# Triangular inverse of the two chunk stages: 128x128 levels replaced by paired 64x64 blocks and one joining level

**Profiler page.** How to read it: one execution, slowest core, us unless ns; L and a number is a source line. 1 busy time by engine, 2 the same in 40 slices (tenths; PEclk the granted TensorE clock), 3 DMA queues, 4 the chain that set the end, 5 groups by cost and what they waited for, 6 DMA issues and landing times. The chain is left out here.

```text
span 3966.1 us, 42606 instructions
## 1 busy us (share of the span) xinstructions
PE 3408.0 (86%) x15600; PEld 2567.8 (65%) x15600; DVE 1943.8 (49%) x2713; ACT 1135.9 (29%) x1542; POOL 34.4 (1%) x48
## 2 busy tenths in 40 slices
PE   3686999988989888998799887896998978789987
PEld 2573988646877675886588665434886763368866
DVE  5748555456634662554522333445444224554443
ACT  0223222114332333112333223233333133333322
POOL 0000000000000000000000000000000000000000
PEclk7897999979999998888899998988999988889989
DMA  4630000025633231000233313102332231023321
GB/s 146 183 114 0 1 0 0 6 76 172 221 89 88 59 82 30 1 1 1 73 97 95 84 44 75 37 0 64 95 95 80 58 76 37 18 64 98 95 80 58
DMA packets 447030, 267.37 MB, mean 67 GB/s; under 512 B 18211, under 2 KB 439866, under 8 KB 446522
## 3 DMA queue, kind: packets, MB, share of 16 engines
q1 hardware_dynamic: 446906, 265.73, 23.0%
HBM read 263.61 MB, written 2.10 MB: 67 GB/s over the span
## 5 line engine op out<-in xcount | busy, mean ns | idle before, releaser
L661 PE MATMUL ps<-rounded,rounded 128*128 128x512 f32 x3040 | 1216.5, 400 | 244.7 <-DVE rounded L721 213.2
L662 PE MATMUL ps<-rounded,rounded 128*128 128x512 f32 x3040 | 1202.7, 396 | 0.0
L663 PE MATMUL ps<-rounded,rounded 128*128 128x512 f32 x3040 | 1201.2, 395 | 0.0
L661 PEld LDWEIGHTS ps<-rounded,rounded 128*128 128x128 f32 x3040 | 583.0, 192 | 399.5 <-DVE rounded L552 169.9
L552 DVE TENSOR_TENSOR rounded<-area,rounded 128x1024 fp32r<-128x1024 f32 (+1 forms) x356 | 456.1, 1294 | 454.2 <-ACT rounded L548 447.6
L663 PEld LDWEIGHTS ps<-rounded,rounded 128*128 128x128 f32 x3040 | 582.7, 192 | 124.2
L662 PEld LDWEIGHTS ps<-rounded,rounded 128*128 128x128 f32 x3040 | 584.6, 192 | 117.6
L548 ACT CAST rounded<-area 128x1024 fp32r<-128x1024 f32 (+1 forms) x356 | 386.4, 1104 | 703.7 <-DMA area<-in_w_down_dram 166.1
L1359 DVE TENSOR_TENSOR area<-ps,const 128x512 f32<-128x512 f32 x144 | 98.6, 690 | 170.7 <-PE ps L1312 170.5
L827 DVE TENSOR_TENSOR area<-stats,ps 128x512 f32 (+1 forms) x88 | 60.5, 688 | 248.0 <-ACT stats L815 178.4
L1312 PE MATMUL ps<-area 128*128 128x128 f32 x1152 | 156.3, 282 | 0.8
(11 more groups left out here) (391 smaller groups left out, 3401.0 us busy)
## 6 DMA issues: line engine op xcount, KB each, us to landing
area<-in_ffn_w_in_dram SPq DMA_DIRECT2D x88, 512.0 KB, 3.8
area<-in_w_up_dram SPq DMA_DIRECT2D x88, 512.0 KB, 3.8
area<-in_ada_w_dram SPq DMA_DIRECT2D x16, 1536.0 KB, 7.8
area<-in_ffn_w_out_dram SPq DMA_DIRECT2D x32, 704.0 KB, 4.6
area<-in_w_down_dram SPq DMA_DIRECT2D x32, 704.0 KB, 4.6
area<-in_ada_w_dram SPq DMA_DIRECT2D x16, 1024.0 KB, 6.7
area<-in_gdn_w_in_dram SPq DMA_DIRECT2D x32, 512.0 KB, 4.1
area<-in_w_in_dram SPq DMA_DIRECT2D x26, 512.0 KB, 3.9
```

Of the source, the lines that this page charges most:

```text
L661: nc.tensor.matmul(bank, w_high[:, s, k], high[r], start=start, stop=False)
L662: nc.tensor.matmul(bank, w_high[:, s, k], low[r], start=False, stop=False)
L663: last = nc.tensor.matmul(bank, w_low[:, s, k], high[r], start=False, stop=stop)
```

**Timings so far.**

| what | value |
|---|---|
| time, median of 3 runs (lowest to highest) | 3965.62 us (3965.52 to 3967.2) |
| profiled execution: span from first to last instruction | 3966.1 us |
| mean granted TensorE clock over the span | 0.907 |
| PE busy | 3408.0 us (86%), 15600 instructions |
| weight loads (PEld) busy | 2567.8 us (65%) |
| DVE (VectorE) busy | 1943.8 us (49%) |
| ACT (ScalarE) busy | 1135.9 us (29%) |

**Task.**

```python
# RWKV-7 mixer, scanned over the tokens
def step(S, inp):
    r_t, k_t, v_t, w_t, a_t, b_t = inp
    sa = jnp.einsum('bhvk,bhk->bhv', S, a_t)
    S = S * w_t[:, :, None, :] + sa[..., None] * b_t[:, :, None, :] + v_t[..., None] * k_t[:, :, None, :]
    return S, jnp.einsum('bhvk,bhk->bhv', S, r_t)

# gated delta rule, in chunks
L = jnp.where(strict, jnp.einsum('bhnid,bhnjd->bhnij', k_beta, k) * decay, 0.0)
tinv = lax.linalg.triangular_solve(eye + L, jnp.broadcast_to(eye, L.shape), left_side=True, lower=True)
u_c = tinv @ v_beta
w_c = tinv @ (k_beta * jnp.exp(gc)[..., None])
...
def step(S, inp):
    q_i, k_i, u_i, w_i, a_i, gl = inp
    v_new = u_i - w_i @ S
    o = q_i @ S + a_i @ v_new
    S = S * gl[..., None, None] + jnp.einsum('bhck,bhcv->bhkv', k_i, v_new)
    return S, o
```

**Modification.** The inverse is now kept for the two 64x64 diagonal blocks alone, both as X (plane 0) and as its transpose (plane 1). Every product of a level becomes two products of 64 rows and 64 columns, at rows 0 to 63 and 64 to 127 of the array. The transposes of X and ScalarE's copies of them go away; instead the second product of a level is made twice, once for X and once for its transpose, and one VectorE operation subtracts both. There are five such levels (2 to 32). A last one joins the two blocks by two 64x64x64 products per head, with ScalarE's copies between and after them; the zero quarter of XT is set once. The seeds' transposes become matmuls with the identity. In both stages the loops over steps are unrolled in the program, and ScalarE copies the output of the step before right after U. The delta stage has the same edits as the RWKV stage shown here.

```diff
 LN_EPS = 1e-5
-LEVELS = (2, 4, 8, 16, 32, 64)
+HALF = 64
+LEVELS = (2, 4, 8, 16, 32)
 def constants():
@@ -48,10 +49,13 @@
         "upper": (i < j) * 1.0,
         "upto": (i <= j) * 1.0,
-        "corner1": ((j % 2 == 1) & (i == j - 1)) * 1.0,
     }
+    at_row, at_col = np.arange(P)[:, None] % HALF, np.arange(HALF)[None, :]
+    parts["halves"] = (at_row == at_col) * 1.0
+    parts["corner1"] = ((at_col % 2 == 1) & (at_row == at_col - 1)) * 1.0
     for b in LEVELS:
-        parts[f"corner{b}"] = (((i // b) % 2 == 1) & (j // b == i // b - 1)) * 1.0
+        parts[f"corner{b}"] = (((at_row // b) % 2 == 1) & (at_col // b == at_row // b - 1)) * 1.0
...
-    XT, X, W = core.slot(4, 2, H, C), place(4, 2048, H, C), place(4, 3072, H, C)
+    XT, X, W = core.slot(4, 2, H, C), place(4, 2048, 2, 2, 4, HALF), place(4, 3072, H, HALF)
...
-        with eng.Fori(0, NC - 1) as c:
-            front(c * 2 + 1, 1, (c * 2, 0, c))
-            front(c * 2 + 2, 0, (c * 2 + 1, 1, c))
-        front(2 * NC - 1, 1, (2 * NC - 2, 0, NC - 1))
+        for n in range(1, 2 * NC):
+            front(n, n % 2, (n - 1, (n - 1) % 2, (n - 1) // 2))
         tail(2 * NC - 1, 1, NC - 1)
...
-                invert_seeds(core, pe, n, G, ident, XT[:, s], *inverse)
+                invert_seeds(core, pe, n, G, X, *inverse)
                 for lev in range(len(LEVELS)):
-                    invert_level(core, pe, n, G, lev, ident, lambda h: gram[s][:, h, 0], X, XT[:, s], W, *inverse)
+                    invert_level(core, pe, n, G, lev, lambda h: gram[s][:, h, 0], X, W, *inverse)
                     if before is not None and lev == 0:
                         u_products(*before)
                     if before is not None and lev == 1:
                         state_and_output(*before)
+                invert_last(core, pe, n, G, lambda h: gram[s][:, h, 0], X, XT[:, s], W, *inverse)
...
-                invert_copies(core, act, n, G, 0, X, XT[:, s], *inverse)
+                invert_copies(core, act, n, G, X, *inverse)
                 if before is not None:
                     u_out(*before)
-                for lev in range(1, len(LEVELS)):
-                    invert_copies(core, act, n, G, lev, X, XT[:, s], *inverse)
-                    if before is not None and lev == 1:
-                        y_out(*before)
+                    y_out(*before)
+                invert_join(core, act, n, G, XT[:, s], W, *inverse)
...
 def bank_of_four(core, b):
-    return core.ps[:, b].rearrange("p (h t) -> p h t", h=4)
-def invert_seeds(core, pe, n, G, ident, XT, seed_sb, x_ps, *rest):
+    return core.ps[:, b, 0:4 * HALF].rearrange("p (h t) -> p h t", h=4)
+def invert_seeds(core, pe, n, G, X, seed_sb, x_ps, *rest):
     for g in range(G):
         pe.wait_ge(seed_sb, n * G + (g + 1))
         for h in range(4):
-            last = core.nc.tensor.transpose(core.ps[:, g, h * C:(h + 1) * C], XT[:, 4 * g + h], ident)
+            for r in (0, HALF):
+                last = core.nc.tensor.matmul(core.ps[r:r + HALF, g, h * HALF:(h + 1) * HALF], X[r:r + HALF, g, 1, h],
+                                             core.const("ident")[r:r + HALF, r:r + HALF], start=True, stop=True)
         last.then_inc(x_ps, 1)
-def invert_level(core, pe, n, G, lev, ident, lower_t, X, XT, W, seed_sb, x_ps, x_sb, w_ps, w_sb, xw_ps, x_new, xt_ps, xt_sb,
-                 xt_last_ps, xt_last):
+def invert_level(core, pe, n, G, lev, lower_t, X, W, seed_sb, x_ps, x_sb, w_ps, w_sb, xw_ps, x_new, *rest):
     nc = core.nc
     nl = len(LEVELS)
     for g in range(G):
         if lev == 0:
             pe.wait_ge(x_sb, n * G + (g + 1))
         else:
-            pe.wait_ge(x_new, n * (G * (nl - 1)) + ((lev - 1) * G + g + 1))
-            for h in range(4):
-                last = nc.tensor.transpose(core.ps[:, 4 + g, h * C:(h + 1) * C], X[:, 4 * g + h], ident)
-            last.then_inc(xt_ps, 1)
+            pe.wait_ge(x_new, n * (G * nl) + ((lev - 1) * G + g + 1))
         for h in range(4):
-            last = nc.tensor.matmul(core.ps[:, g, h * C:(h + 1) * C], lower_t(4 * g + h), X[:, 4 * g + h],
-                                    start=True, stop=True)
+            for r in (0, HALF):
+                last = nc.tensor.matmul(core.ps[r:r + HALF, g, h * HALF:(h + 1) * HALF],
+                                        lower_t(4 * g + h)[r:r + HALF, r:r + HALF], X[r:r + HALF, g, 0, h],
+                                        start=True, stop=True)
         last.then_inc(w_ps, 1)
     for g in range(G):
         pe.wait_ge(w_sb, n * (G * nl) + (lev * G + g + 1))
-        if lev:
-            pe.wait_ge(xt_sb, n * (G * (nl - 1)) + ((lev - 1) * G + g + 1))
         for h in range(4):
-            if lev < nl - 1:
-                last = nc.tensor.matmul(core.ps[:, 2 + g, h * C:(h + 1) * C], XT[:, 4 * g + h], W[:, 4 * g + h],
+            for r in (0, HALF):
+                at = slice(r, r + HALF)
+                nc.tensor.matmul(core.ps[at, 2 + g, h * HALF:(h + 1) * HALF], X[at, g, 1, h], W[at, 4 * g + h],
+                                 start=True, stop=True)
+            for r in (0, HALF):
+                at = slice(r, r + HALF)
+                last = nc.tensor.matmul(core.ps[at, 2 + g, (4 + h) * HALF:(5 + h) * HALF], W[at, 4 * g + h], X[at, g, 1, h],
                                         start=True, stop=True)
-            else:
-                last = nc.tensor.matmul(core.ps[:, 4 + g, h * C:(h + 1) * C], W[:, 4 * g + h], XT[:, 4 * g + h],
-                                        start=True, stop=True)
-        last.then_inc(xw_ps if lev < nl - 1 else xt_last_ps, 1)
-def invert_copies(core, act, n, G, lev, X, XT, seed_sb, x_ps, x_sb, w_ps, w_sb, xw_ps, x_new, xt_ps, xt_sb, *rest):
-    nc = core.nc
+        last.then_inc(xw_ps, 1)
+def invert_last(core, pe, n, G, lower_t, X, XT, W, seed_sb, x_ps, x_sb, w_ps, w_sb, xw_ps, x_new, last_ps, last_sb,
+                xt_last_ps, xt_last):
+    nc = core.nc
+    nl = len(LEVELS)
     for g in range(G):
-        if lev == 0:
-            act.wait_ge(x_ps, n * G + (g + 1))
-            nc.scalar.copy(four(X, g), bank_of_four(core, g)).then_inc(x_sb, 1)
-        else:
-            act.wait_ge(xt_ps, n * (G * (len(LEVELS) - 1)) + ((lev - 1) * G + g + 1))
-            nc.scalar.copy(four(XT, g), bank_of_four(core, 4 + g)).then_inc(xt_sb, 1)
-def invert_start(core, dve, n, G, lower_t, XT, seed_sb, *rest):
-    nc = core.nc
+        pe.wait_ge(x_new, n * (G * nl) + ((nl - 1) * G + g + 1))
+        for h in range(4):
+            last = nc.tensor.matmul(core.ps[HALF:P, g, h * HALF:(h + 1) * HALF], lower_t(4 * g + h)[0:HALF, HALF:P],
+                                    X[0:HALF, g, 0, h], start=True, stop=True)
+        last.then_inc(last_ps, 1)
     for g in range(G):
-        nc.vector.tensor_tensor(four(XT, g), lower_t(g), core.const("corner1").unsqueeze(1).to_broadcast([P, 4, C]), ALU.mult)
+        pe.wait_ge(last_sb, n * G + (g + 1))
+        for h in range(4):
+            last = nc.tensor.matmul(core.ps[0:HALF, 4 + g, h * HALF:(h + 1) * HALF], W[HALF:P, 4 * g + h],
+                                    XT[HALF:P, 4 * g + h, HALF:P], start=True, stop=True)
+        last.then_inc(xt_last_ps, 1)
+def invert_copies(core, act, n, G, X, seed_sb, x_ps, x_sb, *rest):
+    nc = core.nc
+    for g in range(G):
+        act.wait_ge(x_ps, n * G + (g + 1))
+        nc.scalar.copy(X[:, g, 0], bank_of_four(core, g)).then_inc(x_sb, 1)
+def invert_join(core, act, n, G, XT, W, seed_sb, x_ps, x_sb, w_ps, w_sb, xw_ps, x_new, last_ps, last_sb, xt_last_ps, xt_last):
+    nc = core.nc
+    for g in range(G):
+        act.wait_ge(last_ps, n * G + (g + 1))
+        nc.scalar.copy(four(W, g)[HALF:P], bank_of_four(core, g)[HALF:P]).then_inc(last_sb, 1)
+    for g in range(G):
+        act.wait_ge(xt_last_ps, n * G + (g + 1))
+        nc.scalar.mul(four(XT, g)[0:HALF, :, HALF:P], bank_of_four(core, 4 + g)[0:HALF], -1.0).then_inc(xt_last, 1)
+def invert_start(core, dve, n, G, lower_t, X, seed_sb, *rest):
+    nc = core.nc
+    for g in range(G):
+        for r in (0, HALF):
+            at = slice(r, r + HALF)
+            nc.vector.tensor_tensor(X[at, g, 1], lower_t(g)[at, :, at],
+                                    core.const("corner1")[at].unsqueeze(1).to_broadcast([HALF, 4, HALF]), ALU.mult)
     dve.drain()
     for g in range(G):
-        nc.vector.tensor_tensor(four(XT, g), core.const("ident").unsqueeze(1).to_broadcast([P, 4, C]), four(XT, g),
+        nc.vector.tensor_tensor(X[:, g, 1], core.const("halves").unsqueeze(1).to_broadcast([P, 4, HALF]), X[:, g, 1],
                                 ALU.subtract).then_inc(seed_sb, 1)
-def invert_update(core, dve, n, G, lev, X, XT, W, seed_sb, x_ps, x_sb, w_ps, w_sb, xw_ps, x_new, xt_ps, xt_sb, xt_last_ps,
-                  xt_last):
+def invert_update(core, dve, n, G, lev, X, XT, W, seed_sb, x_ps, x_sb, w_ps, w_sb, xw_ps, x_new, *rest):
     nc = core.nc
     nl = len(LEVELS)
     for g in range(G):
```

(49 more changed lines are left out.)

**Estimate beforehand.** The prediction took TensorE to bound both stages: 8.8 us less per inverse, minus 2.8 us for uncovered waits, leaves 6.0 us, 72 us over 12 inverses. It forecast 3894 us, with a range of 3840 to 3985 us.

**Effect.** Change in run time: -1.3%.

The changed kernel takes 3917.82 us (median, 3914.21 to 3921.04) against 3966.41 us before (3965.52 to 3972.07): 48.6 us less. The recorded ratio of the runs is 0.9868 with a 95% interval of 0.9856 to 0.988 (the two medians divide to 0.9878). Forecast were 3894 us, 72 us less; the time lies within the range.

What follows compares the result with a forecast made beforehand.

Steps and rivals of the forecast that it cites:

- TensorE bounded both stages: RWKV and delta stretches: TensorE fills them, busy 336.9 of 345 us and 170.5 of 185 us; VectorE and ScalarE have room.
- The instruction count: TensorE instructions per inverse: 544 instead of 240, as 32 for seeds, 96 for each of five levels, 32 for the join.
- The time of one small instruction: New TensorE products in the inverse: 0.035 us each, so 19 us per inverse, 8.8 us less than before.
- strongest way to be slower: Inverse: quarters do not overlap, pace stays 0.057 us, 31 us per inverse, kernel about 4022 us; slower given 0.16.
- The waits that shorter products uncover: Inverse: masking and a 0.69 us subtraction per level, two ScalarE copies in the join; 2.8 us given back per inverse.
- the ScalarE copy that the forecast named: Joining level: two ScalarE copies in series uncover waits, counted within the 2.8 us per inverse.
- the two terms: Per inverse: 8.8 us less TensorE time and 2.8 us given back for waits, leaving 6.0 us.
- Twelve inverses make 72 us: Whole kernel: 6.0 us saved per inverse, 12 inverses, 72 us in all.
- Nothing outside the two stages moves: Rest of the kernel, outside the RWKV and delta stages: no change in time.

**Why the prediction was right, and where its sum was off.**

**TensorE bounded both stages: right.** Before, it was busy 45.84 of the 47.0 us of an RWKV step and 251.41 of the 274.9 us of the delta stage.

**The instruction count: right.** It was set at 544 instead of 240 per inverse; the whole kernel executes 3648 more, which is 12 x 304.

**The time of one small instruction, estimated at 0.035 us, so 19 us of TensorE per inverse and 8.8 us less than before: right.** In an RWKV step, TensorE's busy time fell from 45.84 to 37.20 us, 8.6 less. From the 27.8 us of before that leaves 19.2 us for 544 instructions, 0.035 each. Inside a group with alternating quarters the pace is even 0.029, against 0.116 before, but the end of each group adds to it (16 instructions take 0.68 us), and the joining level's products stay in one quarter (eight of them take 0.67 us). The smaller product halves the time and the overlap of the quarters halves it again: with the products of one quarter issued in a row, nothing else changed, the pace was 0.058 us and the kernel took 4077 us, 107 us more than before the change. The forecast's strongest way to be slower, products that do not overlap, at 4022 us, was thus a real one. It had the pace right (0.057), but not what came of it: the first step, which has about the same time at half clock as before the change, was only 0.7 us longer (4.7 were forecast per inverse), and the six that followed took 53.6 to 57.0 us instead of 47.0, with 14 to 23 us of each at half clock.

**The waits that shorter products uncover, estimated at 2.8 us per inverse: right in size, not all in place.** TensorE's idle time in a step rose from 1.16 to 3.90 us, 2.7 more. The joining level has 1.06 us of waits, most of it for VectorE's last subtraction (0.35 and 0.54 us) and only 0.17 for the ScalarE copy that the forecast named. The longest single one is the update of the state of the step before, which VectorE does ahead of the masking: TensorE stands idle 1.55 us there, 0.74 before. The forecast did not name it. That it is on the path was shown by moving it behind the masking: a step at full clock fell from 41.1 to 40.2 us. Together the two terms make 5.9 us per step (47.0 to 41.1), where 6.0 were forecast.

**Twelve inverses make 72 us: this step failed, because it held the clock constant.** At 5.9 us each they make 71; measured were 48.6. Most of what is missing is the granted clock, which falls from 2.4 to 1.2 GHz behind the new waits. In the RWKV stage, where every step but the first had run at 1.00 before, 17.1 us of the six middle steps and 13.7 us of the tail ran at half clock: those six steps took 253.6 us instead of 6 x 41.1 = 246.6, and the last step with its tail 58.8 us, where it took 53.2 once the waits were filled. In the delta stage it was 256.5 against 249.7 us. That is 7.0 + 5.6 + 6.8 = 19.4 us. The cause was shown, not only read from the trace: with useless 64x64 products in the waits and the rest as it was, every RWKV step after the first took 41.1 us at a clock of 1.00, and the kernel 3891.45 us against 3964.43, a ratio of 0.9818 instead of 0.9868. In its profiled execution the RWKV stage gained 47.8 us and the delta stage 25.2, 73.0 together: with the clock as it was before, the forecast's 72 come out. With full-size products as filling the ratio was 0.9816. What makes the clock fall was not found in full: with the products of one quarter in a row it stayed at half while TensorE was busy.

The Trainium skill's page TensorE: Matmul & The Clock Gate (A second HAM failure mode: psum-queue depth-cycling) tells of frequent micro-idles of TensorE that make its clock oscillate; this trace agrees, with half clock right behind an idle time of 1.55 us, and behind the joining level's of 0.54 us and less.

**Nothing outside the two stages moves: nearly right.** In the two profiled executions the RWKV stage gained 34.6 us and the delta stage 18.4; the rest, with the same code, took 5.2 us more. More of it ran at the low clock (about 660 against 642 us). With the 64x64 filling the same rest took 7.3 us less than before, so part of this may be spread between executions; why was not tested.

**The loops' unrolling** was given nothing. Alone on the kernel before it gave 4 us with an interval of 0.4 to 8, and nothing inside the two stages of its profiled execution.

The main cause of the measured 48.6 us is that 64x64 products in alternating quarters run at 0.029 us per instruction instead of 0.116 (0.058 by their size alone, the rest by the overlap), which more than pays for 2.3 times as many: TensorE is busy 8.6 us less per inverse. The main cause of what was missing from the forecast is the clock that falls behind the waits this uncovers.

**What to carry to other kernels.**

When TensorE's part shrinks in a stage that it filled, price every wait that it used to hide, other engines' work for the step before included, and then ask what those waits do to its clock: here 5.9 us per inverse were earned and 1.6 lost again to it. Small products pay by the overlap of disjoint quarters, so issue them alternating (0.029 against 0.058 us here). Price them by the group and not by the steady pace, for the end of each group counts. Where a wait can't be removed, moving work out of its way or even filling it with products nobody reads can be worth more than the wait itself.

**What the runs showed of the hardware that was not expected.**

- Work without use made the kernel faster: 80 more instructions in an RWKV step left its length at full clock at 41.1 us and took about 20 us off the kernel (ratio 0.9818 instead of 0.9868).
- A low clock can outlast the wait: with the products of one quarter in a row, it stayed at 0.51 for 17.5 us while TensorE was busy 16.71 us of them, and rose only after the full-size products of the next step had begun. With alternating quarters the low stretches inside the steps lasted 3.4 us. What decides on the return was not isolated.
- The moment of a fall is not fixed: the same 1.55 us wait was followed by half clock at 440 us and by full clock at 567 us, so of the six equal steps in the middle three took 41.1 us and three 42.5 to 43.9.
- Both diagonal quarters write the same PSUM bank, on different partitions, at 0.029 us per instruction, without a sign that one waits for the other.
